# Stick-breaking attention of four heads: one pipeline of 48 blocks in place of four pipelines of 12

## The chip, the cores and the metric

The kernel runs on one core of a Trainium2 chip, in 32-bit floating point throughout. The metric is the device time of one execution in microseconds (us), as a median over runs. Engines are named as in the profile: PE is TensorE's matmul, PEld its weight load, DVE is VectorE, ACT is ScalarE, POOL is GpSimd and SP is SyncE, which here only issues transfers.

## What is computed

The program is three transformer-like blocks in a row over 1024 positions of width 1024. The change touches one part of the second block, the stick-breaking attention of four heads of width 64:

```python
def stick_breaking_attention(q, k, v):
    """A[t,s] = beta[t,s] * prod_{s<j<t} (1 - beta[t,j]), s < t, beta = sigmoid(q.k/sqrt(d))."""
    ...
        z = jnp.einsum('bhtd,bhsd->bhts', qb, kb).astype(jnp.float32) * scale
        causal = s_idx < t_idx
        log_beta = jax.nn.log_sigmoid(z)
        log_one_minus = jnp.where(causal, jax.nn.log_sigmoid(-z), 0.0)
        tail = lax.cumsum(log_one_minus, axis=3, reverse=True) - log_one_minus
        weights = masked_exp(causal, log_beta + tail)
        outs.append(jnp.einsum('bhts,bhsd->bhtd', weights, vb.astype(jnp.float32)))
    ...
a_out = stick_breaking_attention(...)
y_a = merge_heads(a_out) * jax.nn.silu(a_g.astype(jnp.float32))
```

Beside it, the same stage computes 12 tiles of the block's input projection (`proj = x @ w_in`), which have nothing to do with the attention and fill TensorE's time between its steps.

## The kernel before

The stage is the function `stick_breaking` (lines 1852 to 2188). Scores are held with keys on the partitions and 512 queries in a row. A head has two groups of 512 queries and, per group, the key tiles of 128 that are at or before them, latest first: 4 and 8, so 12 blocks (`todo`, `NB`). A block on the diagonal covers only part of the 512 queries (`start`): the 12 blocks of a head are 128, 256, 384, 512, then again 128, 256, 384, 512 and four more times 512 columns wide.

A block n passes through these steps, named by the helper functions in the code:

- `score` (PE, lines 1977 to 1990): z = K Q, with the causal mask added by a matmul on diagonal tiles (L1985, L1986, L1989). It waits until DVE has made `lb` of block n-3 (the three buffers of z).
- `decay` (ACT, L2062, L2063): abs, then exp(-|z|).
- `logarithm` (ACT, L2071): ln(1 + e), which makes the softplus's smooth part.
- `soft` (DVE, L2114, L2116): `sp`, the softplus of z, then `lb`, the log of beta.
- `sum_up` (DVE, L2127, L2130): the running sum over the blocks so far.
- `tail` (PE, L2000, L2002, L2005): the sum over later keys, from `sp` and the running sum.
- `logw` (DVE, L2137): log weight = lb - tail.
- `weight` (ACT, L2078): exp of it. It waits for `logw` of its block and, since there are three weight buffers, for `values` of block n-3.
- `values` (PE, L2016): O += V w. The first block of a group also waits until DVE has taken O of the group before (`finish`).

ACT goes by groups of three blocks, since exp and ln stand in different tables and each switch is an ACT_TABLE_LOAD: three `decay`, the three `weight` of the group before, then three `logarithm`:

```python
for g in range(0, NB + 3, 3):
    for n in range(g, min(g + 3, NB)):
        decay(h, n)
    for n in range(max(g - 3, 0), g):
        weight(h, n)
    for n in range(g, min(g + 3, NB)):
        logarithm(h, n)
```

PE goes by positions. At position n of a head it issues `score` of block n+3, `tail` of block n, a quarter of a projection half-tile (`gate_quarter`, four matmuls, L1959; the last four positions of the last head have none), and `values` of block n-3. Before position 0 stand the scores of blocks 0 to 2; positions 12 to 14 hold `values` alone. Then the next head begins: this is the drained pipeline.

V comes in pairs of heads (`VT`); `turn` transposes half of a pair on PE (L1971) and `keep` copies it to the two V buffers on ACT (L2052). Since V of two heads is all there is room for, the pair for heads 2 and 3 is turned at the start of head 2, and `keep` waits for all `values` of head 1. At a head's start ACT also takes the sigmoid of the gate (L2085), POOL scales Q (L2186) and makes silu (L2188). DVE's `take` (L2157) copies a projection half-tile out of PSUM. On SP, `send` stores a head's output after DVE's second `finish` of that head, and `fetch` then loads Q, K and gate of the head two further on into the same buffers; SP also loads the projection's weights and stores its tiles.

What sets the order is this program order of each engine's queue, with semaphores between them; no scheduler moves anything.

Of the kernel before, what the change touches and what calls it, by code (L numbers as in the profile page):

```python
# [15 lines left out]
P = 128  # L16
T = 1024
HT = 512
# [1348 lines left out]
HD = 64  # L1367
# [484 lines left out]
def stick_breaking(nc, q, k, v_pairs, gate, y, H, ident, later, ones, before, act_in, w, out):  # L1852
# [13 lines left out]
    with Stage(nc, "stick") as r:  # L1866
# [4 lines left out]
        V = [r.sb(f"v{s}", [P, KD, HD]) for s in range(2)]  # L1871
# [40 lines left out]
        with nc.Block() as block:  # L1912
# [33 lines left out]
            def _(pe):  # L1946
# [29 lines left out]
                for i in range(H // 2):  # L1976
                    def score(h, s, n):
                        g, b = todo[n]
                        z, q_ = Z[n % 3], Q[s][:, g * HT:(g + 1) * HT]
                        keys = K_[s][:, b * P:(b + 1) * P]  # L1980

                        pe.wait_ge(lb_ready, done(h, n - 3))
                        a = start(n)
                        if diagonal(n):
                            nc.tensor.matmul(z[:, a:a + P], keys, q_[:, a:a + P], start=True, stop=False)  # L1985
                            mm = nc.tensor.matmul(z[:, a:a + P], ident[:, :], before[:, :], start=False, stop=True)  # L1986
                            a += P
                        if a < HT:
                            mm = nc.tensor.matmul(z[:, a:], keys, q_[:, a:], start=True, stop=True)  # L1989
                        mm.then_inc(z_ready, 1)  # L1990

                    def tail(h, n):

                        pe.wait_ge(sp_ready, done(h, n))
                        pe.wait_ge(logw_ready, done(h, n - 2))
                        a, t, s_ = start(n), TL[n % 2], soft_[n % 3]

                        e = a + P if diagonal(n) else a
                        if e > a:
                            mm = nc.tensor.matmul(t[:, a:e], later[:, :], s_[:, a:e], start=True, stop=True)  # L2000
                        if e < HT:
                            nc.tensor.matmul(t[:, e:], later[:, :], s_[:, e:], start=True, stop=False)  # L2002

                            pe.wait_ge(run_ready, done(h, n - 1))
                            mm = nc.tensor.matmul(t[:, e:], ones[:, :], run[(n - 1) % 3][:, e:], start=False, stop=True)  # L2005
                        mm.then_inc(tail_ready, 1)

                    def values(h, s, n):
                        g, b = todo[n]
                        pe.wait_ge(w_ready, done(h, n))  # L2010
                        if first(n):

                            pe.wait_ge(y_ready, y_done(h, g) - 1)

                        a = 0 if first(n) else start(n)
                        nc.tensor.matmul(O[:, a:], V[s][:, b, :], weights(n)[:, a:], start=first(n), stop=b == 0)\  # L2016
                          .then_inc(pv_done, 1)

                    for s in range(2):
                        h = i * 2 + s  # L2020
                        if s == 0:
                            turn(i, 0)
                        pe.wait_ge(loaded[s], (i + 1) * 48)
                        pe.wait_ge(q_scaled, h + 1)
                        for n in range(3):
                            score(h, s, n)
                        for n in range(NB + 3):
                            if n + 3 < NB:
                                score(h, s, n + 3)
                            if n < NB:  # L2030
                                tail(h, n)
                            if n == 1 and s == 0:
                                turn(i, 1)
                            m = STICK_AHEAD + 4 * STICK_SHARE * h + n
                            if n < 4 * STICK_SHARE and m < 4 * STICK_TILES:
                                gate_quarter(m)
                            if n == 3:
                                pe.wait_ge(v_ready, 2 * i + 2)
                            if n >= 3:
                                values(h, s, n - 3)  # L2040

            @block.scalar
            def _(act):
                ach = Chain(act, act_own)
                act.wait_ge(padded, 1)
                act.sem_inc(w_ready, 3)
                def keep(i, half):
                    act.wait_ge(v_turned, 2 * i + half + 1)
                    if half == 0:
                        act.wait_ge(pv_done, done(2 * i, -1))  # L2050
                    for s in range(2):
                        ins = nc.scalar.activation(V[s][:, half * (KD // 2):(half + 1) * (KD // 2), :],  # L2052
                                                   TV[:, :, s * HD:(s + 1) * HD], ACT.Copy)
                    ins.then_inc(v_ready, 1)

                for i in range(H // 2):

                    def decay(h, n):

                        act.wait_ge(z_ready, h * NB + n + 1)  # L2060
                        a, e = start(n), E_[n % 3]
                        ach.step(nc.scalar.activation(e[:, a:], Z[n % 3][:, a:], ACT.Abs))  # L2062
                        nc.scalar.activation(e[:, a:], e[:, a:], ACT.Exp, scale=-1.0).then_inc(exp_ready, 1)  # L2063

                    def logarithm(h, n):

                        act.wait_ge(exp_ready, h * NB + n + 1)

                        act.wait_ge(lb_ready, done(h, n - 3))
                        a = start(n)  # L2070
                        nc.scalar.activation(L[n % 3][:, a:], E_[n % 3][:, a:], ACT.Ln, bias=1.0).then_inc(log_ready, 1)  # L2071

                    def weight(h, n):
                        act.wait_ge(logw_ready, done(h, n))

                        act.wait_ge(pv_done, done(h, n - 3))
                        a = start(n)
                        nc.scalar.activation(weights(n)[:, a:], lb[n % 3][:, a:], ACT.Exp).then_inc(w_ready, 1)  # L2078

                    for s in range(2):  # L2080
                        h = i * 2 + s
                        if s == 0:
                            keep(i, 0)
                        act.wait_ge(loaded[s], (i + 1) * 48)
                        nc.scalar.activation(SG[s][:, :], G[s][:, :], ACT.Sigmoid).then_inc(sig_ready, 1)  # L2085
                        for g in range(0, NB + 3, 3):
                            for n in range(g, min(g + 3, NB)):
                                decay(h, n)
                            for n in range(max(g - 3, 0), g):
                                weight(h, n)  # L2090
                            for n in range(g, min(g + 3, NB)):
                                logarithm(h, n)
                            if g == 0 and s == 0:
                                keep(i, 1)

            @block.vector
            def _(dve):
# [8 lines left out]
                for i in range(H // 2):  # L2106
                    def soft(h, n):
                        z, Ln, s_, l_, a = Z[n % 3], L[n % 3], soft_[n % 3], lb[n % 3], start(n)
                        dve.wait_ge(log_ready, h * NB + n + 1)

                        dve.wait_ge(tail_ready, done(h, n - 3))
                        dve.wait_ge(w_ready, done(h, n - 3))

                        nc.vector.scalar_tensor_tensor(s_[:, a:], z[:, a:], 0.0, Ln[:, a:], ALU.max, ALU.add)\  # L2114
                          .then_inc(sp_ready, 1)
                        nc.vector.scalar_tensor_tensor(l_[:, a:], z[:, a:], 0.0, Ln[:, a:], ALU.min, ALU.subtract)\  # L2116
                          .then_inc(lb_ready, 1)

                    def sum_up(h, n):

                        a, s_ = start(n), soft_[n % 3]
                        e = a + P if diagonal(n) else a
                        dve.wait_ge(sp_ready, done(h, n))

                        dve.wait_ge(tail_ready, done(h, n - 2))
                        if e > a:
                            ins = nc.vector.tensor_copy(run[n % 3][:, a:e], s_[:, a:e])  # L2127
                        if e < HT:
                            dve.wait_ge(run_ready, done(h, n - 1))
                            ins = nc.vector.tensor_tensor(run[n % 3][:, e:], run[(n - 1) % 3][:, e:], s_[:, e:], ALU.add)  # L2130
# [1764 lines left out]
```

## Time and profile before

| | us |
|---|---|
| median of 3 runs | 5443.0 (5442.29 to 5450.13) |
| the profiled execution, its own time | 5437.8 |
| its span | 5435.9 |
| PE busy | 4848.3 (89%) |
| DVE busy | 2699.4 (50%) |
| ACT busy | 1042.0 (19%) |
| the stage of the change, from its first to its last instruction on PE and DVE | 2085.5 to 2504.3 |

The span runs from the first to the last instruction of the profiled execution; its own time has 1.9 us more around it. Times in the rows below are us from the span's start. A row of the timeline gives start, duration, engine, line, operation, out<-in with partitions x elements, how often, and in brackets how long the engine sat idle before and what ended that. Matmuls in 32 bits appear as two records each, so "x8" is four of them. PE's ends are modelled and overlap the next start a little.

### The profile page before, as it was taken

What the parts mean: (1) busy time and instruction counts of PE and PEld (TensorE: products, weight loads), DVE (VectorE), ACT (ScalarE), POOL (GpSimd) and SP (SyncE); (2) the same over time, 40 slices, a digit from 0 to 9 for tenths busy, and PEclk for the clock granted to TensorE, in tenths of its full rate; (3) what the DMA queues carried; (4) which work ended last, traced back from release to release, by engine and by line L of the source; (5) the groups of instructions that cost most, each with busy time, mean ns of one, the idle gap of its engine ahead of it and who ended that gap; (6) DMA issues with size and microseconds to landing.
All of it is one profiled execution on the core that took longest, in us unless ns stands there. A gap on an engine that the chain in (4) does not pass through costs nothing. (4 is left out here: it accounts for less than half of the span.)

```text
span 5435.9 us, 43521 instructions
## 1 busy us (share of the span) xinstructions
PE 4848.3 (89%) x16224; PEld 2483.1 (46%) x16224; DVE 2699.4 (50%) x3760; ACT 1042.0 (19%) x1548; POOL 356.0 (7%) x242
## 2 busy tenths in 40 slices
PE   8988787899999898888977869988999988999996
PEld 3434443344444343343643324435888843444442
DVE  6545643735555431223534342554344355756767
ACT  1003331100001002343221110223334321110101
POOL 0014401000000000001220000000000010000000
PEclk9999998999999898888989989997999989999998
DMA  2221202211111222112122022444121021111112
GB/s 98 80 100 35 82 35 97 78 39 47 47 39 62 81 84 60 43 34 81 55 94 102 16 81 100 158 146 106 36 52 48 20 101 63 41 45 47 43 43 77
DMA packets 191861, 366.19 MB, mean 67 GB/s; under 512 B 102975, under 2 KB 104527, under 8 KB 190888
## 3 DMA queue, kind: packets, MB, share of 16 engines
q1 hardware_dynamic: 175576, 319.39, 17.5%
q0 software_dynamic: 8016, 29.36, 1.5%
q10 hardware_dynamic: 8064, 14.68, 0.7%
q8 instruction: 131, 2.15, 0.2%
q14 instruction: 74, 0.61, 0.0%
HBM read 264.65 MB, written 98.73 MB: 67 GB/s over the span
## 5 line engine op out<-in xcount | busy, mean ns | idle before, releaser
L157 PE MATMUL mlp_bank<-mlp_u,mlp_s 128*128 128x512 f32 x864 | 380.6, 596 | 5.4 <-DVEq L241 5.4
L157 PE MATMUL p_bank<-p_t,p_s 128*128 128x512 f32 x720 | 315.9, 595 | 3.6 <-DVEq L681 3.6
L157 PE MATMUL mlp_bank<-mlp_u,mlp_w 128*128 128x512 f32 x648 | 289.8, 597 | 15.3 <-DVEq L558 15.3
L157 PE MATMUL mlp_bank<-mlp_x,mlp_s 128*128 128x512 f32 x608 | 273.3, 592 | 0.0
L157 PEld LDWEIGHTS mlp_bank<-mlp_u,mlp_s 128*128 128x128 f32 x864 | 165.5, 192 | 215.8 <-issue 212.9
L2962 PE MATMUL rwin_half<-in_h,rwin_w 128*128 128x512 f32 x512 | 230.4, 609 | 21.7 <-DMA rwin_w<-in_w_in 10.9
L221 ACT ACTIVATE mlp_p<-mlp_bank 128x512 f32<-128x512 f32 x70 | 41.4, 591 | 953.3 <-PE mlp_bank L157 929.2
L157 PEld LDWEIGHTS p_bank<-p_t,p_s 128*128 128x128 f32 x720 | 137.1, 191 | 178.1 <-issue 176.3
L157 PEld LDWEIGHTS mlp_bank<-mlp_u,mlp_w 128*128 128x128 f32 x648 | 123.4, 191 | 172.4 <-issue 153.7
L231 DVE TENSOR_TENSOR mlp_sum_u<-mlp_bank,mlp_p 128x512 f32<-128x512 f32 x70 | 48.4, 692 | 307.3 <-PE mlp_bank L157 306.1
L1959 PE MATMUL stick_tile<-stream_x,stick_fw 128*128 128x512 f32 x384 | 187.3, 634 | 13.8 <-DMA stick_fw<-in_w_in 13.0
L2384 PE MATMUL lin_tile<-stream_x,lin_w 128*128 128x512 f32 x384 | 178.4, 613 | 13.4 <-DMA lin_w<-in_w_in 8.1
L157 PEld LDWEIGHTS mlp_bank<-mlp_x,mlp_s 128*128 128x128 f32 x608 | 115.5, 190 | 145.4 <-issue 140.2
L157 PE MATMUL mlp_bank<-tail_z,mlp_w 128*128 128x512 f32 x352 | 157.4, 600 | 13.1 <-DMA mlp_w<-in_w_up 13.1
L2962 PEld LDWEIGHTS rwin_half<-in_h,rwin_w 128*128 128x128 f32 x512 | 99.2, 195 | 151.3 <-issue 125.5
L221 ACT ACTIVATE p_p<-p_bank 128x512 f32<-128x512 f32 x30 | 17.9, 597 | 736.3 <-PE p_bank L157 736.3
L157 PE MATMUL mlp_bank<-tail_z,mlp_s 128*128 128x512 f32 x352 | 158.2, 592 | 0.0
L462 ACT ACTIVATE mlp_cv<-mlp_raw,mlp_taps 128x1024 f32<-128x1024 f32 x44 | 54.6, 1240 | 455.4 <-DVEq L477 455.4
L157 PE MATMUL mlp_bank<-mlp_x,mlp_w 128*128 128x512 f32 x304 | 136.7, 592 | 0.0
L1959 PEld LDWEIGHTS stick_tile<-stream_x,stick_fw 128*128 128x128 f32 x384 | 79.0, 210 | 105.0 <-issue 100.6
L3582 DVE TENSOR_REDUCE mix_st<-mix_s 128x1 f32<-128x128 f32 (+3 forms) x64 | 48.5, 757 | 139.0 <-PE mix_s L3423 138.9
L2384 PEld LDWEIGHTS lin_tile<-stream_x,lin_w 128*128 128x128 f32 x384 | 71.7, 194 | 95.9 <-issue 83.5
(684 smaller groups left out, 8640.8 us busy)
## 6 DMA issues: line engine op xcount, KB each, us to landing
mlp_w<-in_w_up SPq DMA_DIRECT2D x76, 512.0 KB, 4.2
proj<-p_ev SPq DMA_DIRECT2D x38, 512.0 KB, 2.6
p_w<-in_w_in SPq DMA_DIRECT2D x36, 512.0 KB, 5.9
mlp_w<-in_w_down SPq DMA_DIRECT2D x32, 512.0 KB, 4.6
first_w<-in_w_in SPq DMA_DIRECT2D x24, 512.0 KB, 5.9
p_w<-in_w_out SPq DMA_DIRECT2D x24, 512.0 KB, 5.9
hgnx_merge_g<-proj SPq DMA_DIRECT2D x8, 1536.0 KB, 7.5
mlp_w<-in_w_down SPq DMA_DIRECT2D x24, 384.0 KB, 3.6
```

The source lines that it names most:

```text
L157: mm = nc.tensor.matmul(self.bank[product - 1][:, :], lhs[:, p, :], rhs(name, p), start=p == 0, stop=p == kp - 1)
L221: nc.scalar.activation(self.p1[:, :], self.bank[0][:, :], ACT.Copy).then_inc(self.copied, 1)
L231: ch.step(nc.vector.tensor_tensor(self.u[:, :], p6, self.p1[:, :], ALU.add))
L462: nc.scalar.activation(cv[i][:, :], raw[i][:, :], ACT.Identity, bias=t[:, 3:4], scale=t[:, 2:3])\
L1959: mm = nc.tensor.matmul(tile_acc[:, :], fw[t % 2][:, k * P:(k + 1) * P], act_in[:, k, e * HT:(e + 1) * HT], start=k == 0, stop=k == KD - 1)
L2384: mm = nc.tensor.matmul(tile_acc[h][:, :], W[t % 2][:, k * P:(k + 1) * P], act_in[:, k, h * HT:(h + 1) * HT], start=k == 0, stop=k == KD - 1)
L2962: mm = nc.tensor.matmul(half_acc[h][:, :], W[t % 2][:, k * P:(k + 1) * P], act_in[:, k, h * HT:(h + 1) * HT], start=k == 0, stop=k == KD - 1)
L3582: ch.step(nc.vector.tensor_reduce(m, S[:, 0:w], AX.X, ALU.max))
```

## The change

The loops over pairs, heads and blocks become one loop over 48 blocks (`at`, head and block by `divmod(at, NB)`) on PE, ACT and DVE. Semaphore counts were already running over all heads (`done(h, n)`), so the waits of each step stay as they are. V gets a buffer for each head, and the pair of heads 2 and 3 is turned in the middle of head 1. The second `finish` of a head moves to block 3 of the next head on DVE.

```diff
-        V = [r.sb(f"v{s}", [P, KD, HD]) for s in range(2)]
+        V = [r.sb(f"v{h}", [P, KD, HD]) for h in range(H)]
...
+                turn(0, 0)
+                for at in range(H * NB + 3):
+                    if at == 0:
+                        begin(0)
                         for n in range(3):
-                            score(h, s, n)
-                        for n in range(NB + 3):
-                            if n + 3 < NB:
-                                score(h, s, n + 3)
-                            if n < NB:
-                                tail(h, n)
-                            if n == 1 and s == 0:
-                                turn(i, 1)
...
+                            score(0, 0, n)
+                    h, n = divmod(at + 3, NB)
+                    if h < H:
+                        if n == 0:
+                            begin(h)
+                        score(h, h % 2, n)
+                    h, n = divmod(at, NB)
+                    if h < H:
+                        tail(h, n)
+                    if at == 1:
+                        turn(0, 1)
+                    if h % 2 and n in (4, 7) and h + 1 < H:
+                        turn((h + 1) // 2, n // 7)
+                    if STICK_AHEAD + at < 4 * STICK_TILES:
+                        gate_quarter(STICK_AHEAD + at)
+                    h, n = divmod(at - 3, NB)
+                    if at >= 3:
+                        if h % 2 == 0 and n == 0:
+                            pe.wait_ge(v_ready, h + 2)
+                        values(h, h % 2, n)
...
-                    if half == 0:
-                        act.wait_ge(pv_done, done(2 * i, -1))
...
+                for g in range(0, H * NB + 3, 3):
+                    h, n = divmod(g, NB)
+                    if n == 0 and h < H:
+                        act.wait_ge(loaded[h % 2], (h // 2 + 1) * 48)
+                        nc.scalar.activation(SG[h % 2][:, :], G[h % 2][:, :], ACT.Sigmoid).then_inc(sig_ready, 1)
+                    for at in range(g, min(g + 3, H * NB)):
+                        decay(*divmod(at, NB))
+                    for at in range(max(g - 3, 0), g):
+                        weight(*divmod(at, NB))
+                    for at in range(g, min(g + 3, H * NB)):
+                        logarithm(*divmod(at, NB))
...
+                    if h and n == 3:
+                        finish(h - 1, (h - 1) % 2, 1)
...
```

`begin(h)` holds the two waits for the head's loads and its scaled Q. POOL's and SP's code is unchanged.

Three places show how the order moves. The first is PE at position 9 of head 0, the last full group of the head (`stick_z0` with `stick_q1` is block 0 of head 1). Before:

```order
L2016 MATMUL stick_o<-stick_w2,stick_v0 64x256
L2002 MATMUL stick_tl1<-stick_sp0,sb_later 128x512
L2005 MATMUL stick_tl1<-stick_run2,main_ones 128x512
L1959 MATMUL stick_tile<-stream_x,stick_fw1 128x512 x4
L2016 MATMUL stick_o<-stick_w0,stick_v0 64x384
```

Now:

```order
L2015 MATMUL stick_o<-stick_w2,stick_v0 64x256
L1984 MATMUL stick_z0<-stick_q1,stick_k1 128x128
L1985 MATMUL stick_z0<-sb_before,main_ident 128x128
L2001 MATMUL stick_tl1<-stick_sp0,sb_later 128x512
L2004 MATMUL stick_tl1<-stick_run2,main_ones 128x512
L1959 MATMUL stick_tile<-stream_x,stick_fw1 128x512 x4
L2015 MATMUL stick_o<-stick_w0,stick_v0 64x384
```

The score of the next head's block 0 now stands ahead of the tail of block 9; before, no score stood at this position.

The second is PE at positions 2 and 3 of head 1, where the second group of a head begins. Before:

```order
L1985 MATMUL stick_z2<-stick_q1,stick_k1 128x128
L1986 MATMUL stick_z2<-sb_before,main_ident 128x128
L1989 MATMUL stick_z2<-stick_q1,stick_k1 128x128
L2000 MATMUL stick_tl0<-stick_sp2,sb_later 128x128
L2002 MATMUL stick_tl0<-stick_sp2,sb_later 128x256
L2005 MATMUL stick_tl0<-stick_run1,main_ones 128x256
L1959 MATMUL stick_tile<-stream_x,stick_fw0 128x512 x4
L1985 MATMUL stick_z0<-stick_q1,stick_k1 128x128
```

Now:

```order
L1984 MATMUL stick_z2<-stick_q1,stick_k1 128x128
L1985 MATMUL stick_z2<-sb_before,main_ident 128x128
L1988 MATMUL stick_z2<-stick_q1,stick_k1 128x128
L1999 MATMUL stick_tl0<-stick_sp2,sb_later 128x128
L2001 MATMUL stick_tl0<-stick_sp2,sb_later 128x256
L2004 MATMUL stick_tl0<-stick_run1,main_ones 128x256
L1959 MATMUL stick_tile<-stream_x,stick_fw0 128x512 x4
L2015 MATMUL stick_o<-stick_w2,stick_v0 64x512
L1984 MATMUL stick_z0<-stick_q1,stick_k1 128x128
```

The values of head 0's block 11 now stand between the quarter and the next score; before, all values of head 0 lay ahead of head 1's first score.

The third is ACT from the last logarithm of head 0 to the first logarithm of head 1, a piece of it. Before:

```order
L2071 ACTIVATE stick_L2<-stick_e2 128x512
L2078 ACT_TABLE_LOAD
L2078 ACTIVATE stick_w0<-stick_lb0 128x512
L2078 ACTIVATE stick_w1<-stick_lb1 128x512
L2078 ACTIVATE stick_w2<-stick_lb2 128x512
L2085 ACT_TABLE_LOAD
L2085 ACTIVATE stick_sg1<-stick_g1 64x1024
L2062 ACTIVATE stick_e0<-stick_z0 128x128
```

Now:

```order
L2065 ACTIVATE stick_e2<-stick_e2 128x384
L2080 ACTIVATE stick_w0<-stick_lb0 128x512
L2080 ACTIVATE stick_w1<-stick_lb1 128x512
L2080 ACTIVATE stick_w2<-stick_lb2 128x512
L2073 ACT_TABLE_LOAD
L2073 ACTIVATE stick_L0<-stick_e0 128x128
L2073 ACTIVATE stick_L1<-stick_e1 128x256
L2073 ACTIVATE stick_L2<-stick_e2 128x384
```

The last three weights of head 0 now stand behind the decays of head 1's blocks 0 to 2 and directly ahead of their logarithms, and no longer have a table load of their own.

## Rows read from the trace of the kernel before

**Rows 1.** Busy time by engine (us, count), granted clock: the whole stage.
```profile
2085.52:2504.27 418.75, 368.17 (x928) 161.97 (x928) 115.03 (x248) 149.28 (x244) 20.37 (x8) 0.89 0.13 40
```

**Rows 2.** Waits of the stage: who for whom; us, times, longest.
```profile
ACT stick_w L2078 <- PE stick_o L2016: 56.0, 14, 5.7
...
PE stick_tl L2002 <- DVE stick_sp L2114: 13.9, 4, 3.5
```

**Rows 3.** As Rows 1, pause to pause: four groups of head 1, two of head 2.
```profile
2210.53:2232.75 22.22, 18.95 (x54) 9.64 (x54) 5.20 (x16) 10.53 (x21) 2.76 (x1) 0.85 0.14 33
2232.75:2255.41 22.66, 21.62 (x59) 9.57 (x58) 5.12 (x15) 5.63 (x10) 0.00 (x0) 0.92 0.14 46
2255.41:2281.56 26.15, 22.70 (x52) 9.54 (x52) 8.90 (x17) 9.15 (x14) 0.00 (x0) 0.93 0.11 41
2281.56:2313.27 31.71, 28.27 (x68) 11.78 (x68) 9.44 (x15) 10.02 (x15) 0.21 (x1) 0.89 0.16 48
2313.27:2338.49 25.22, 19.88 (x58) 10.29 (x58) 5.40 (x16) 12.99 (x26) 4.89 (x2) 0.80 0.11 25
2338.49:2359.45 20.96, 19.92 (x59) 8.83 (x58) 5.12 (x15) 5.64 (x10) 0.00 (x0) 1.00 0.14 50
```

**Rows 4.** Timeline, all engines: the pause before the third group of head 1.
```profile
2255.50 0.42 ACT L2078 ACTIVATE stick_w<-stick_lb 128x256 f32<-128x256 f32 x1 [3.17 <-PE stick_o L2016]
...
2257.23 1.56 ACT L2071 ACTIVATE stick_L<-stick_e 128x384 f32<-128x384 f32 x3
2257.78 0.56 DVE L2114 SCALAR_TENSOR_TENSOR stick_sp<-stick_z,stick_L 128x384 f32<-128x384 f32 x1 [6.14 <-ACT stick_L L2071]
2258.26 0.55 DVE L2116 SCALAR_TENSOR_TENSOR stick_lb<-stick_z,stick_L 128x384 f32<-128x384 f32 x1
...
2258.86 1.12 PE L1989 MATMUL stick_z<-stick_q,stick_k 64*128 64x512 f32 x2 [3.46 <-DVE stick_lb L2116]
```

**Rows 5.** The same before the fourth group of head 1.
```profile
2281.66 0.63 ACT L2078 ACTIVATE stick_w<-stick_lb 128x512 f32<-128x512 f32 x1 [3.79 <-PE stick_o L2016]
...
2283.60 1.67 ACT L2071 ACTIVATE stick_L<-stick_e 128x512 f32<-128x512 f32 x3
2284.26 0.69 DVE L2114 SCALAR_TENSOR_TENSOR stick_sp<-stick_z,stick_L 128x512 f32<-128x512 f32 x1 [5.98 <-ACT stick_L L2071]
2284.87 0.68 DVE L2116 SCALAR_TENSOR_TENSOR stick_lb<-stick_z,stick_L 128x512 f32<-128x512 f32 x1
2285.00 2.08 PE L2002 MATMUL stick_tl<-stick_sp,sb_later 128*128 128x512 f32 x2 [3.45 <-DVE stick_sp L2114]
```

**Rows 6.** The same at the start of head 1, and PE's first wait in head 2.
```profile
2212.92 1.03 ACT L2071 ACTIVATE stick_L<-stick_e 128x128 f32<-128x128 f32 x3
2213.26 0.29 DVE L2114 SCALAR_TENSOR_TENSOR stick_sp<-stick_z,stick_L 128x128 f32<-128x128 f32 x1 [5.36 <-ACT stick_L L2071]
2213.47 0.28 DVE L2116 SCALAR_TENSOR_TENSOR stick_lb<-stick_z,stick_L 128x128 f32<-128x128 f32 x1
...
2213.80 0.79 PE L1985 MATMUL stick_z<-stick_q,stick_k 64*128 64x128 f32 x2 [3.28 <-DVE stick_lb L2116]
...
2318.61 0.79 PE L1985 MATMUL stick_z<-stick_q,stick_k 64*128 64x128 f32 x2 [5.34 <-DVE stick_lb L2116]
```

**Rows 7.** The same before the second group of head 1.
```profile
2229.95 0.52 ACT L2078 ACTIVATE stick_w<-stick_lb 128x384 f32<-128x384 f32 x1 [0.54 <-DVE stick_lb L2137]
...
2233.79 0.49 PE L1985 MATMUL stick_z<-stick_q,stick_k 64*128 64x128 f32 x2 [1.04 <-DVE stick_lb L2116]
```

**Rows 8.** As Rows 1, pause to pause: two of eight pieces of the later merge stage.
```profile
2876.40:2889.70 13.30, 10.56 (x24) 4.48 (x24) 6.12 (x5) 2.76 (x1) 0.00 (x0) 1.00 0.42 148
...
2903.00:2919.40 16.40, 13.64 (x25) 5.61 (x24) 6.13 (x5) 2.76 (x1) 0.00 (x0) 0.79 0.33 120
```

**Rows 9.** Timeline: POOL's scaling of Q for head 2, after its load.
```profile
2214.94 2.76 POOL L2186 TENSOR_SCALAR stick_q<-stick_q 64x1024 f32<-64x1024 f32 x1 [4.82 <-DMA stick_g<-proj]
```

**Rows 10.** Timeline, ACT: the table load at the end of head 0.
```profile
2191.98 1.28 ACT L2078 ACT_TABLE_LOAD   x1 [8.63 <-PE stick_o L2016]
```

More of the change, by code:

```diff
@@ new lines, in values, with begin @@
+                def values(h, s, n):
+                    g, b = todo[n]
+                    pe.wait_ge(w_ready, done(h, n))
+                    if first(n):
+                        pe.wait_ge(y_ready, y_done(h, g) - 1)
+                    a = 0 if first(n) else start(n)
+                    nc.tensor.matmul(O[:, a:], V[h][:, b, :], weights(n)[:, a:], start=first(n), stop=b == 0)\
+                      .then_inc(pv_done, 1)
+                def begin(h):
+                    pe.wait_ge(loaded[h % 2], (h // 2 + 1) * 48)
+                    pe.wait_ge(q_scaled, h + 1)
@@ L2054, in keep @@
                     ins.then_inc(v_ready, 1)
[L2056 to L2094, printed above, removed]
@@ new lines, in weight @@
+                def weight(h, n):
+                    act.wait_ge(logw_ready, done(h, n))
+                    act.wait_ge(pv_done, done(h, n - 3))
+                    a = start(n)
+                    nc.scalar.activation(weights(n)[:, a:], lb[n % 3][:, a:], ACT.Exp).then_inc(w_ready, 1)
+                keep(0, 0)
+                for g in range(0, H * NB + 3, 3):
[9 more added lines that the diff above has]
+                        logarithm(*divmod(at, NB))
+                    if g == 0:
+                        keep(0, 1)
+                    if h % 2 and n in (3, 6) and h + 1 < H:
+                        keep((h + 1) // 2, n // 6)
@@ new lines, in take @@
+                def take(half):
+                    t, e = divmod(half, 2)
+                    if half >= 2 * STICK_TILES:
+                        return
+                    dve.wait_ge(half_done, half + 1)
+                    if t >= 2 and e == 0:
+                        dve.wait_ge(ev_sent[t % 2], 16 * (t // 2))
+                    nc.vector.tensor_copy(ev[t % 2][:, e * HT:(e + 1) * HT], tile_acc[:, :]).then_inc(half_taken, 1)
+                for half in range(STICK_AHEAD // 2):
+                    take(half)
@@ new lines, in _ @@
+                for at in range(H * NB):
+                    h, n = divmod(at, NB)
+                    soft(h, n)
+                    if at and at % 2 == 0:
+                        take(STICK_AHEAD // 2 + at // 2 - 1)
+                    if h and n == 3:
+                        finish(h - 1, (h - 1) % 2, 1)
+                    sum_up(h, n)
+                    if n % 3:
+                        logw(h, n - 1)
+                    if n % 3 == 2:
+                        logw(h, n)
+                    if n == 7:
+                        finish(h, h % 2, 0)
```

181 lines of the change are left out of this document (71 added, 110 removed).

## The prediction

> **What bounds the kernel now.** I read the whole stage first: busy time by engine and the granted clock. PE is busy 368.17 of 418.75 us, DVE 115.03, ACT 149.28, and the clock is 0.89 [rows 1]. So PE sets the stage's length, and the change leaves PE's matmuls as they are, in number and in shape. What it can move is the 50.6 us in which PE stands still, and what the lower clock after such a pause costs. The stage is alone on its core between two barriers, so its gain or loss is the kernel's.
>
> The timeline then shows where PE stands still. Each head has four pauses, one for each of its groups of three blocks. In head 1 they are 3.28, 1.04, 3.46 and 3.45 us [rows 4 to 7]; head 3 has the same, and heads 0 and 2 have 5.34 in place of the 3.28 [rows 6]. The four heads sum to 49.1; the other 1.5 is at the stage's start and in small gaps.
>
> The pauses inside a head have one cause, and it is not the drain. Follow the third group: `values` ends on PE, and only then does ACT begin the `weight` of the group's last block. The bracket says PE's L2016 released it, and so it was 14 times in the stage [rows 2, 4]. Behind that weight stand, on ACT, the table load and `logarithm`, then on DVE `sp` and `lb`, and on `lb` waits PE's next `score`. `values` is the last thing PE does at its position, so while this chain runs PE has nothing else. The group of rows after it shows the same with a `tail` that waits for `sp` [rows 5]. The wait is the one for a free weight buffer: weight n waits for values n-3.
>
> The two cheap pauses of a head are those where this wait is absent. At a head's start the chain is only the first decay, table load and logarithm: 3.28. Before the second group, weight 2 was released by DVE's log weight, not by PE, since all values of the head before were long done [rows 7]; the chain ran beside the quarter of projection, and 1.04 was left. The drain bought that.
>
> **The change part by part.** *Position 9 of heads 0 to 2.* A score now stands ahead of the tail. It waits for `lb`, the tail waited for `sp` alone, and `lb` begins 0.61 us after `sp` [rows 5]. So each of these pauses grows from 3.45 to about 4.06: +0.6, three times, **+1.8**.
>
> *Start of heads 1 to 3.* The first three scores, the sigmoid and the decays of the next head now lie beside the quarters of the last group, where ACT is idle most of the time (10.02 busy in 31.71 [rows 3]). The pause does not vanish: the weight of block 11 now stands ahead of the next logarithm and waits for values 8. From the rows: 0.10 from the end of values (PE's idle 3.46 before 2258.86 begins at 2255.40) to the weight at 2255.50 [rows 4], 1.94 from a 512-wide weight to the first logarithm [rows 5], then 0.34 to `sp`, 0.21 to `lb` and 0.33 to PE for a 128-wide block [rows 6]. That is 2.92 where 3.28, 5.34 and 3.28 stood: **-3.2**.
>
> *Second group of heads 1 to 3.* Weight 2 now waits for values 11 of the head before, which PE issues behind the quarter. Take the pause of the third group, 3.46, and put this group's widths in. The weight has 384 columns for 256, 0.52 for 0.42 [rows 4, 7]. The next block has 512 for 384: 0.66 for 0.55 from logarithm to `sp`, 0.61 for 0.48 on to `lb`, and 0.68 for 0.55 in `lb` itself [rows 4, 5]. Sum 3.46 + 0.10 + 0.11 + 0.13 + 0.13 = 3.93 in place of 1.04: +2.9, three times, **+8.7**.
>
> Together PE stands still 7.3 us longer.
>
> *The clock.* After a pause the granted clock is low for a while. Its price is roughly PE's busy time in the piece times what the clock lacks to 1. The third and fourth group of head 1 give 22.70 x 0.07 = 1.6 and 28.27 x 0.11 = 3.1; the second shows it directly, 21.62 busy at 0.92 against 19.92 at 1.00 in head 2, 1.7 [rows 3]. The head starts give 18.95 x 0.15 = 2.8, and 4.0 in head 2, at most, since part of the low stretch falls into the pause [rows 3]; for the three I take 9.0. Of the 1.04 pauses, that of head 1 cost 1.7 and that of head 2 nothing; I count 1.7 for the three. So 10.7 goes. In its place come three pauses of 3.93, for which I take 2.8, near the upper of 1.6 and 3.1 as they are longer than both, and three of 2.92. For these the nearest rows pull apart. The merge stage pauses 13.30 - 10.56 = 2.74 in its pieces, which last 13.30 at clock 1.00 but once 16.40 at 0.79 [rows 8], so 0 to 3.1; the same place in the stage paid up to 2.8 after 3.28. I take the middle, 1.7. New: 3 x 2.8 + 3 x 1.7 = 13.5, so **+2.8**. Between the ends, 4.8 and 18.6, it is -5.9 to +7.9.
>
> *What costs nothing.* The two transposes and four copies of V for heads 2 and 3 move from head 2's start into head 1; PE's time for them is the same, and ACT has room. The second `finish` of a head, one DVE multiplication, moves three blocks on. With it, on SP, move the store of y and the loads of Q, K and gate two heads on, and POOL's scaling. PE needs that Q six positions later, two groups, 22.22 + 22.66 or some 44 us [rows 3]. Before, it was scaled 7.2 us after head 1's first scores ended (2210.53 to 2217.7 [rows 3, 9]). The projection's weights are fetched ahead of these on SP, two tiles early. If this cover were gone, `begin` would hold PE.
>
> *Table loads.* Three of ACT's disappear, one per head boundary, 1.28 us each. In head 0 ACT had waited 8.63 us for PE before the load [rows 10], while PE went on with tail and quarter: not on the path, so 0. The Trainium skill (ScalarE: Activation LUTs, Rules for kernel authors) says to do all of one table set before switching and to budget 2.7 us a switch. By its price the three would give 8.1 us back if they lay on the path; the trace has 1.28.
>
> **Sum.** 1.8 - 3.2 + 8.7 + 2.8 = +10.1 us, 0.19%. The profiled execution, 5437.8 in all, would become 5447.9. The median of the runs shown lies 5.2 above it, so I forecast a median of 5453. With the clock's ends, +1.4 to +15.2, the forecast's own range is 5444 to 5459. About 0.2%, 10.9 us, can be told from no change in this kernel, so slower starts at 5453.9 and faster ends at 5432.1.
>
> **The rivals.** *The drain was the cost (faster).* If the pipeline ran through, the three head starts would lose their pauses whole, 11.9 us, and 9.0 of clock with them, while the second group stayed at 1.04: 5443.0 - 20.9 + 1.8 = 5424. It decides on one thing: that weights 11 and 2 are released by the log weight, under the quarter, and not by values. For it speaks that the head starts in fact go from 5.34 to less; against it the bracket of every full group [rows 4, 5]. 6%.
>
> *The second group stays cheap.* If only the head starts go to 2.92 and weight 2 finds its values done, the stillness changes by 1.8 - 3.2 = -1.4 and the clock by 5.1 - 9.0 = -3.9: 5438. The order speaks against it, since values 11 now stand behind the quarter. 12%.
>
> *The table loads count.* Then 3 x 1.28 come off the forecast: 5449. That is the rule of the Trainium skill named above, as a mechanism: ACT late at the boundary, PE waiting for it. No PE wait at the drain is in the trace. 5%.
>
> *A late Q.* The loads issued after the moved `finish` hold PE at `begin` of heads 2 and 3. It would take more than 44 us from there; at one pause of 5 us each and its clock, 5453 + 16 = 5469. 4%.
>
> **How the numbers follow.** The forecast has 73%. Its centre is 0.9 below the bound for slower and its clock term spreads by some 7 either way, so I give it a little less than half on each side; with the late Q, slower is 0.42. The early weights and a share of the second rival give faster 0.09. The rest, 0.49, is within 0.2%. The likeliest time is 5453. For 8 in 10 the range goes from 5440, which takes in the table loads and most of the cheap second group with run scatter, to 5461, the upper end with 2 us of scatter.
>
> **What would show it.** Right: PE has 16 pauses still; before score 15, 27 and 39 some 2.9 us, before score 18, 30 and 42 some 3.9, at position 9 of heads 0 to 2 some 4.1, all ended by `lb`; PE's stillness in the stage near 58 us; ACT's L2080 released by PE's L2015 at each group; three table loads fewer. Wrong: pauses at head starts under 1 us, second-group pauses near 1, a wait of PE for POOL or a load, or a busy PE time in the stage that moves by more than 8 us, which would put the clock term outside its bounds.

## The result and the profile after

Median after 5452.96 us (20 runs, 5445.20 to 5467.22), before 5442.73 (20 runs, 5436.68 to 5450.18): ratio 1.0018, 95% interval 1.0011 to 1.0025. The kernel became 10.2 us slower; the forecast was 10.1. At 0.18% that lies just inside the 0.2% which the prediction counted as no change, though the interval excludes 1: with so many runs the loss can be told.

The page of after, its span and busy times:

```profile
span 5451.8 us, 43516 instructions
## 1 busy us (share of the span) xinstructions
PE 4856.2 (89%) x16224; PEld 2486.0 (46%) x16224; DVE 2700.3 (50%) x3760; ACT 1038.0 (19%) x1545; POOL 356.0 (7%) x242
```

As many matmuls as before, three ACT instructions fewer (the table loads), and a longer span. In the windows of after (stretch and its length, then busy us and count of PE, PEld, DVE, ACT and POOL, granted clock, DMA share, GB/s) the first row answers to [rows 1], the others, pause to pause from position 9 of head 0 to position 9 of head 1, to [rows 3]:

```profile
2083.06:2513.88 430.82, 372.60 (x928) 164.17 (x928) 114.50 (x248) 144.97 (x241) 20.38 (x8) 0.89 0.13 39
...
2178.28:2207.03 28.75, 24.61 (x59) 10.63 (x58) 8.15 (x13) 10.53 (x16) 2.34 (x1) 0.88 0.00 0
2207.03:2231.11 24.08, 21.15 (x61) 9.75 (x60) 5.49 (x16) 7.34 (x14) 0.00 (x0) 0.93 0.13 44
2231.11:2258.63 27.52, 23.59 (x62) 10.95 (x62) 6.01 (x16) 8.85 (x16) 2.77 (x1) 0.88 0.28 76
2258.63:2286.88 28.25, 24.79 (x56) 10.32 (x56) 8.90 (x17) 9.59 (x16) 0.00 (x0) 0.88 0.11 38
```

The stage grew from 418.75 to 430.82 us, by 12.1. Of this 4.4 is PE's busy time for the same 928 records, and 7.6 is PE standing still: 430.82 - 372.60 = 58.2, where 50.6 stood. The mean granted clock, 0.89 in both stages, doesn't show where the 4.4 comes from. Added up from the granted clock in the two traces, 83.2 us of PE's busy time lie under the lower level of 1.2 GHz in after and 76.1 in before, where more of the low clock fell into the pauses. At half speed these 7.1 us make some 3.5 of the 4.4; the other 0.9 stays open. The rest of the two profiled executions differs by another 3.8 us (5017.1 to 5021.0), in stages that the change doesn't touch; a single pair of profiles is no closer than that.

Where PE stands still: the timeline of after, PE's pauses from position 9 of head 0 to that of head 2, and the last one.

```profile
2182.42 0.76 PE L1984 MATMUL stick_z<-stick_q,stick_k 64*128 64x128 f32 x2 [4.14 <-DVE stick_lb L2118]
...
2209.95 0.49 PE L1984 MATMUL stick_z<-stick_q,stick_k 64*128 64x128 f32 x2 [2.92 <-DVE stick_lb L2118]
...
2235.04 0.72 PE L1984 MATMUL stick_z<-stick_q,stick_k 64*128 64x128 f32 x2 [3.94 <-DVE stick_lb L2118]
...
2262.09 1.74 PE L1988 MATMUL stick_z<-stick_q,stick_k 64*128 64x512 f32 x2 [3.46 <-DVE stick_lb L2118]
...
2291.01 0.77 PE L1984 MATMUL stick_z<-stick_q,stick_k 64*128 64x128 f32 x2 [4.13 <-DVE stick_lb L2118]
...
2318.86 0.49 PE L1984 MATMUL stick_z<-stick_q,stick_k 64*128 64x128 f32 x2 [2.92 <-DVE stick_lb L2118]
...
2343.95 0.49 PE L1984 MATMUL stick_z<-stick_q,stick_k 64*128 64x128 f32 x2 [3.93 <-DVE stick_lb L2118]
...
2397.42 0.76 PE L1984 MATMUL stick_z<-stick_q,stick_k 64*128 64x128 f32 x2 [4.13 <-DVE stick_lb L2118]
...
2499.42 2.07 PE L2001 MATMUL stick_tl<-stick_sp,sb_later 128*128 128x512 f32 x2 [3.54 <-DVE stick_sp L2116]
```

Every group still pauses, though no head drains any more, and all but the last end on `lb`. A head start is 2.92, its second group 3.94, its third 3.46, position 9 4.13. Before it was 3.28 or 5.34, 1.04, 3.46 and 3.45 [rows 4 to 7].

What fills the new 3.94: the timeline of after, all engines, ahead of the score at 2235.04 shown above. It answers to [rows 7].

```profile
2230.03 1.07 PE L2015 MATMUL stick_o<-stick_w,stick_v 128*64 128x512 f32 x2
...
2231.20 0.52 ACT L2080 ACTIVATE stick_w<-stick_lb 128x384 f32<-128x384 f32 x1 [4.44 <-PE stick_o L2015]
...
2231.74 1.28 ACT L2073 ACT_TABLE_LOAD   x1
2233.04 1.14 ACT L2073 ACTIVATE stick_L<-stick_e 128x512 f32<-128x512 f32 x3
...
2233.70 0.69 DVE L2116 SCALAR_TENSOR_TENSOR stick_sp<-stick_z,stick_L 128x512 f32<-128x512 f32 x1 [6.43 <-ACT stick_L L2073]
...
2234.31 0.68 DVE L2118 SCALAR_TENSOR_TENSOR stick_lb<-stick_z,stick_L 128x512 f32<-128x512 f32 x1
```

The same weight of 384 columns that DVE's log weight released before [rows 7] now waits 4.44 us for PE's `values`; the table load, the logarithm, `sp` and `lb` come behind it, and PE has nothing left at that position. The waits of after say the same of the whole stage (who for whom; us, times, longest), as [rows 2] did:

```profile
ACT stick_w L2080 <- PE stick_o L2015: 53.8, 15, 4.4
...
PE stick_z L1984 <- DVE stick_lb L2118: 39.4, 11, 5.3
```

### The profile page after: what moved, and what is told of

Read it like the earlier page. It is cut to its first block and busy times, and to the rows that moved or that the text cites. A ratio compares the mean times of both kernels' runs of the same rounds, so it can differ in the third digit from the quotient of the medians.

```text
span 5451.8 us, 43516 instructions
## 1 busy us (share of the span) xinstructions
PE 4856.2 (89%) x16224; PEld 2486.0 (46%) x16224; DVE 2700.3 (50%) x3760; ACT 1038.0 (19%) x1545; POOL 356.0 (7%) x242
## 5 line engine op out<-in xcount | busy, mean ns | idle before, releaser
L157 PE MATMUL mlp_bank<-mlp_u,mlp_w 128*128 128x512 f32 x648 | 291.0, 599 | 15.4 <-DVEq L558 15.4
L1959 PE MATMUL stick_tile<-stream_x,stick_fw 128*128 128x512 f32 x384 | 186.7, 633 | 13.0 <-DMA stick_fw<-in_w_in 12.2
L2384 PEld LDWEIGHTS lin_tile<-stream_x,lin_w 128*128 128x128 f32 x384 | 71.7, 194 | 95.8 <-issue 83.2
```

Of the source, the lines that this page charges most:

```text
L157: mm = nc.tensor.matmul(self.bank[product - 1][:, :], lhs[:, p, :], rhs(name, p), start=p == 0, stop=p == kp - 1)
L1959: mm = nc.tensor.matmul(tile_acc[:, :], fw[t % 2][:, k * P:(k + 1) * P], act_in[:, k, e * HT:(e + 1) * HT], start=k == 0, stop=k == KD - 1)
L2384: mm = nc.tensor.matmul(tile_acc[h][:, :], W[t % 2][:, k * P:(k + 1) * P], act_in[:, k, h * HT:(h + 1) * HT], start=k == 0, stop=k == KD - 1)
```

## The experiments

Theory A, that of the prediction: three weight buffers tie weight n to values n-3; with `values` last at its position, this puts a chain from ACT over DVE to PE into every group, and the drain had let the first two groups of each head escape it. Rival B: the loss comes from what else the change moves (position 9's tail behind the score, the order of PE's work, the table loads, or V and Q). If A holds, taking the buffers' wait away must remove the pauses of all groups but the first two of head 0 and the last of the stage, and the pipeline without drain must then be the faster of the two. The kernels before ran beside these with medians of 5442.96 (12 runs) and 5443.66 (13 runs); ratios are to them.

### Six weight buffers in the changed kernel

```diff
-        E_, L, soft_, lb, W, run = ([r.sb(f"{n}{s}", [P, HT]) for s in range(3)] for n in ("e", "L", "sp", "lb", "w", "run"))
+        E_, L, soft_, lb, run = ([r.sb(f"{n}{s}", [P, HT]) for s in range(3)] for n in ("e", "L", "sp", "lb", "run"))
+        W = [r.sb(f"w{s}", [P, HT]) for s in range(6)]
...
-            return first_w[todo[n][0]] if first(n) else W[n % 3]
+            return first_w[todo[n][0]] if first(n) else W[n % 6]
...
-                    act.wait_ge(pv_done, done(h, n - 3))
+                    if h * NB + n >= 6:
+                        act.wait_ge(pv_done, done(h, n - 6))
```

> The one pipeline of 48 blocks with six weight buffers in place of three, so that a weight waits for the values of six blocks back. If the pauses come from the weight's wait for values three blocks back, behind the quarter of projection: every pause from the third group of head 0 on shrinks from 2.9 to 4.1 us to under 1 us, only 5.3, 1.0 and the last 3.5 stay; PE stands still some 18 us in the stage in place of 57.5, and with the clock the median comes to 5390 to 5400, clearly faster than both kernels. If the pauses are ACT's own doing (table load and batches of three, whatever the buffers): pauses as before, about 5453. If only the drain at a head's end costs time: no change against the one pipeline, about 5453.

Measured: 5378.5 us (5377.16 to 5381.66), ratio 0.9881 [0.9866, 0.9896]; 74 us less than the change alone. Windows of this kernel, the stage and a stretch of it:

```profile
2086.13:2441.79 355.66, 341.08 (x928) 148.45 (x928) 114.36 (x248) 144.56 (x241) 20.38 (x8) 0.97 0.16 47
...
2176.53:2239.36 62.83, 62.01 (x180) 27.77 (x180) 20.01 (x47) 26.54 (x47) 5.10 (x2) 1.00 0.17 50
```

Its timeline, at position 9 of head 0:

```profile
2173.28 0.63 ACT L2082 ACTIVATE stick_w<-stick_lb 128x512 f32<-128x512 f32 x1 [0.45 <-DVE stick_lb L2141]
...
2177.32 0.46 PE L1985 MATMUL stick_z<-stick_q,stick_k 64*128 64x128 f32 x2 [0.79 <-DVE stick_lb L2120]
...
2179.74 3.60 PE L1960 MATMUL stick_tile<-stream_x,stick_fw 128*128 128x512 f32 x8
```

And its waits, the only large one that `stick_w` has left:

```profile
ACT stick_w L2082 <- DVE stick_lb L2141: 12.8, 14, 2.9
```

The weight is now released by the log weight, and what was a pause of 4.14 is 0.79. PE's stillness in the stage fell from 58.2 to 14.6 us. The other 31.5 us of the 75.2 are PE's busy time, 372.60 to 341.08 for the same matmuls in the same order: with the pauses goes the low clock behind them. It is 1.00, the upper level of 2.4 GHz, through the second row's 62.83 us. The time is 11.5 us below the expected range: more pause went than expected, and more clock came back. This carries A: the wait for a free weight buffer makes the pauses.

### The same six buffers in the kernel before

The same edit, applied to the kernel that drains at each head.

> The kernel before, drained after each head, with six weight buffers. Buffer theory: the third and fourth group's pauses (3.45 each) go under 1 us, head starts keep 3.3 and 5.3 and the second group 1.0, so PE stands still some 31 us in place of 50 and the time is about 5443 - 20 - 12 of clock = 5411; slower than the one pipeline with six buffers by 12 to 20 us, which is then what draining costs. ACT's own doing, or a drain that is the only cost: about 5443.

Measured: 5402.39 us (5395.94 to 5407.37), ratio 0.9928 [0.9914, 0.9941]. Its windows, the stage:

```profile
2086.73:2465.77 379.04, 351.61 (x928) 154.34 (x928) 114.68 (x248) 148.86 (x244) 20.37 (x8) 0.93 0.15 45
```

Its timeline, the starts of heads 1 and 2:

```profile
2205.05 0.79 PE L1986 MATMUL stick_z<-stick_q,stick_k 64*128 64x128 f32 x2 [3.28 <-DVE stick_lb L2118]
...
2297.48 0.79 PE L1986 MATMUL stick_z<-stick_q,stick_k 64*128 64x128 f32 x2 [5.34 <-DVE stick_lb L2118]
```

Here the drain's own price can be read. The groups inside a head have lost their long pauses (only the stage's last, 3.54, stays), and the head starts keep 3.28 and 5.34 to the hundredth [rows 6]. The time is 8.6 us below the expected 5411. The four kernels make a square of medians:

| | three weight buffers | six |
|---|---|---|
| drained at each head | 5442.7 | 5402.4 |
| one pipeline of 48 | 5453.0 | 5378.5 |

Joining the heads costs 10 us with three buffers and gains 24 with six, somewhat more than expected of it. That the edit's sign depends on the buffers fits A, and no form of B that charges the joined order for itself.

### The values ahead of the quarter

In the changed kernel PE's quarter of projection goes behind `values`; buffers stay at three.

```diff
-                    if STICK_AHEAD + at < 4 * STICK_TILES:
-                        gate_quarter(STICK_AHEAD + at)
...
                         values(h, h % 2, n)
+                    if STICK_AHEAD + at < 4 * STICK_TILES:
+                        gate_quarter(STICK_AHEAD + at)
```

> The one pipeline with three weight buffers, but the values of block n-3 are issued ahead of the quarter of projection in place of behind it. Buffer theory: the weight is released some 3.5 us earlier and its chain of about 4 us runs beside the quarter, pauses under 1 us, about the same as six buffers: 5390 to 5400. If it needs more buffers, not an earlier release, or if ACT is the limit: about 5453.

Measured: 5383.94 us (5381.55 to 5384.81), ratio 0.9891 [0.9876, 0.9906]. Its windows, the stage:

```profile
2084.72:2447.35 362.63, 348.52 (x928) 146.99 (x928) 113.99 (x248) 144.56 (x241) 20.38 (x8) 0.97 0.15 46
```

Its timeline, position 9 of head 0 and the quarter there:

```profile
2176.11 0.46 PE L1984 MATMUL stick_z<-stick_q,stick_k 64*128 64x128 f32 x2 [0.60 <-DVE stick_lb L2118]
...
2179.42 3.70 PE L1959 MATMUL stick_tile<-stream_x,stick_fw 128*128 128x512 f32 x8
```

The wait for the buffer is still in the program, but it now ends a quarter (3.6 us) earlier than PE's work at that position, and the chain runs under the quarter. So it isn't the number of buffers as such that cost, it is that their release was the last thing PE did. PE stands still 14.1 us, no more than with six buffers, but it is busy 7.4 us longer. The clock can't be the cause: 17.1 us of its busy time lie under the lower level, 18.2 with six buffers. So the order of the matmuls has a price of its own, which a later experiment meets again. The time is 6.1 us below the expected range.

### Buffers of their own for the second groups

Only the waits across the head boundary are taken away: blocks 1 and 2 of a head get buffers of their own, so a head's first three weights no longer wait for values 9 to 11 of the head before. The wait of weight 2 for values 11 is the one that holds PE.

```diff
+        early = [r.sb(f"early{s}", [P, HT]) for s in range(2)]
...
+            if n in (1, 2):
+                return early[n - 1]
...
-                    act.wait_ge(pv_done, done(h, n - 3))
+                    if n > 2:
+                        act.wait_ge(pv_done, done(h, n - 3))
+                    elif h:
+                        act.wait_ge(pv_done, done(h - 1, n))
```

> The one pipeline in which blocks 1 and 2 of each head have weight buffers of their own, so that the weights of a head's first three blocks find their buffer free. Buffer theory: only the pauses before the second group of heads 1 to 3 go, from 3.93 to under 1.1 us; all others stay at 2.9, 3.46 and 4.1. PE stands still some 9 to 11 us less, and with the clock the median is 5434 to 5440, that is, the change's whole loss against the drained kernel comes from these three places. Rival, the loss comes from the moved scores or from transfers at the head boundary: about 5453.

Measured: 5429.97 us (5421.57 to 5436.04), ratio 0.9975 [0.9964, 0.9986]. Its windows, the stage, then the former first two groups of head 1 as one piece:

```profile
2086.41:2493.27 406.86, 360.18 (x928) 158.25 (x928) 114.69 (x248) 144.96 (x241) 20.38 (x8) 0.92 0.14 41
...
2210.35:2254.81 44.46, 41.51 (x123) 19.02 (x122) 11.58 (x32) 16.19 (x30) 2.76 (x1) 0.96 0.24 71
```

Its timeline, where PE's pause before the second group of head 1 was (no bracket, no wait):

```profile
2233.35 1.07 PE L2018 MATMUL stick_o<-stick_w,stick_v 128*64 128x512 f32 x2
2234.45 0.49 PE L1987 MATMUL stick_z<-stick_q,stick_k 64*128 64x128 f32 x2
```

This wait is worth 23 us of the median, more than the change lost: without it, the pipeline of 48 beats the kernel before by 13. The pauses before the second groups of heads 1 to 3 went to 0.03, the others stayed. The stage is 24.0 us shorter, of which 11.5 are stillness and 12.4 busy time; the clock again gave back more than I had priced, and the time is 4.0 us below the expected range.

### The tail ahead of the score

For the +1.8 of position 9, and for B: PE's `tail(n)` goes ahead of `score(n+3)`, so that it waits for `sp` alone.

```diff
+                    h, n = divmod(at, NB)
+                    if h < H:
+                        tail(h, n)
                     h, n = divmod(at + 3, NB)
                     if h < H:
...
-                    h, n = divmod(at, NB)
-                    if h < H:
-                        tail(h, n)
```

> The one pipeline with three weight buffers, and at each position the tail of block n ahead of the score of block n+3. The tail waits for sp alone, which is 0.6 us ahead of lb. If the first term of the sum is right, the pauses at position 9 of heads 0 to 2 go from 4.13 back to about 3.5, ended by sp, and where the tail is wide enough to cover lb the others lose some 0.5 each too: PE stands still 4 to 8 us less, median 5443 to 5450. Rival, the score's place does not matter, since what PE wins at the pause it waits for again behind the tail: 5453.

Measured: 5460.02 us (5455.4 to 5470.78), ratio 1.0036 [1.0023, 1.0049]. The expectation missed. Its windows, the stage:

```profile
2083.32:2520.30 436.98, 384.75 (x928) 161.03 (x928) 112.37 (x248) 145.11 (x241) 20.39 (x8) 0.89 0.13 39
```

Its timeline, position 9 of head 0 and the next position's quarter:

```profile
2183.92 2.08 PE L2001 MATMUL stick_tl<-stick_sp,sb_later 128*128 128x512 f32 x2 [3.45 <-DVE stick_sp L2117]
...
2195.66 3.70 PE L1959 MATMUL stick_tile<-stream_x,stick_fw 128*128 128x512 f32 x8
```

The quarter at the same place in the timeline of after:

```profile
2194.62 3.60 PE L1959 MATMUL stick_tile<-stream_x,stick_fw 128*128 128x512 f32 x8
```

The pauses did shrink, as expected: position 9 to 3.45, ended by `sp`, and the stillness from 58.2 to 52.2 us, although the stage's last pause grew from 3.54 to 4.89. But PE is busy 12.2 us longer. Position 10, which runs at full clock in both, shows where: from the start of its first matmul to that of the next position it takes 7.80 us here (2192.50 to 2200.30) and 7.60 in after (2191.55 to 2199.15). In the order of the change score stands behind `values`, which also uses 64 of the 128 rows or columns, and the quarter behind `tail`, where both use all; here score stands between tail and quarter, and each step is to the other kind. That is 0.2 us at each of some 44 positions, at most about 9 of the 12 us. The clock has the rest: the mean is 0.89 in both, but 92.2 us of PE's busy time lie under the lower level here and 83.2 in after, 4.5 us at half speed, which leaves 7.7 for the order. Why more work fell under the lower level, though the pauses are shorter, stays open.

### V kept per head in the kernel before

The change also gives each head its own V buffer, so that V for heads 2 and 3 is turned early. This part alone, in the drained kernel, in a single run:

```diff
-        V = [r.sb(f"v{s}", [P, KD, HD]) for s in range(2)]
+        V = [r.sb(f"v{h}", [P, KD, HD]) for h in range(H)]
...
-                        if s == 0:
-                            turn(i, 0)
+                        if h == 0:
+                            turn(0, 0)
...
+                            if s == 1 and n in (4, 7) and h + 1 < H:
+                                turn(i + 1, n // 7)
```

> The kernel before, drained, with the change's V alone: a buffer for each head and the second pair turned in the middle of head 1. Head 2's first pause goes from 5.34 to 3.28 as in heads 1 and 3, the other pauses stay; 2 to 3 us faster than before, which one look cannot tell by time but the pauses show. If instead V's place or ACT's copies in head 1 hold something up, a pause in head 1 grows.

Measured: 5432.81 us in one run, among runs of before from 5431.98 to 5454.17, so the time alone tells nothing. Its windows, the stage:

```profile
2083.73:2500.49 416.76, 368.22 (x928) 162.02 (x928) 114.77 (x248) 149.19 (x244) 20.37 (x8) 0.89 0.13 40
```

Its timeline, the start of head 2:

```profile
2315.73 0.80 PE L1985 MATMUL stick_z<-stick_q,stick_k 64*128 64x128 f32 x2 [3.28 <-DVE stick_lb L2118]
```

The 5.34 at head 2's start [rows 6] becomes 3.28: the 2.06 between them was the turning and copying of V. The stage is 2.0 us shorter and PE's busy time is unchanged, so in this pair of profiles these 2 us of the pause had cost no clock, where the prediction had charged head 2's start 1.2 more than head 1's.

### Six buffers, and the quarters moved to where nothing covers

With six buffers two long pauses are left, 5.35 at the stage's start and 3.54 at its end, where no quarter covers the chain. Of the four quarters issued up front, one goes behind head 0's first scores and one to the end.

```diff
-STICK_AHEAD = 4
+STICK_AHEAD = 3
...
-                for m in range(STICK_AHEAD):
+                for m in range(2):
...
                             score(0, 0, n)
+                        gate_quarter(2)
...
-                    if at and at % 2 == 0:
-                        take(STICK_AHEAD // 2 + at // 2 - 1)
+                    if at % 2:
+                        take((at + 1) // 2)
```

> The one pipeline with six weight buffers, where of the four quarters of projection ahead of the attention one goes into the first pause of head 0 (behind its first three scores) and one to the end (position 44). If PE's stillness and the clock after it are all that is left to win, the first pause goes from 5.35 to about 2 us and the last from 3.5 to under 1, 6 to 7 us, and 3 to 6 us of clock: 5366 to 5372, faster than six buffers alone. If quarters only move a pause elsewhere: 5378.

Measured: 5363.52 us (5361.21 to 5367.4), ratio 0.9854 [0.9836, 0.9872]: the fastest of all, 79 us below the kernel before, 89 below the change and 2.5 below the expected range. Its windows, the stage:

```profile
2085.26:2427.10 341.84, 335.08 (x928) 146.23 (x928) 119.10 (x248) 144.57 (x241) 20.40 (x8) 0.99 0.16 50
```

Its timeline, the first score that PE waits for:

```profile
2104.33 0.49 PE L1985 MATMUL stick_z<-stick_q,stick_k 64*128 64x128 f32 x2 [1.71 <-DVE stick_lb L2121]
```

PE stands still 6.8 us of the 341.84, at a clock of 0.99; the pause at the start is 1.71, and the one at the end is gone. PE's own work is what is left of the stage.

## Why the prediction was right

*Position 9.* Taken +0.6 three times; measured 4.14, 4.13 and 4.13 for 3.45, so +2.1 in place of +1.8. As said, the score waits for `lb` where the tail had waited for `sp`.

*Head starts.* Taken 2.92 at each, -3.2; measured 2.92 three times. The chain put together from rows of three other places was exact, though three times 2.92 for 3.28, 5.34 and 3.28 makes -3.1 and not -3.2.

*Second groups.* Taken 3.93; measured 3.94, 3.93 and 3.94, +8.7 as forecast. This term gave the change its sign, and the kernel with buffers of its own for these blocks shows it directly: without the wait, 5430.0.

*Stillness.* +7.3 forecast, +7.6 measured; 58 us forecast in all, 58.2 measured.

*The clock.* +2.8 forecast, +4.4 measured in PE's busy time, inside the ends of -5.9 and +7.9. By the rule of the prediction, busy time times what the mean clock lacks, the pieces behind 2.92 have 21.15 x 0.07 = 1.5 (taken 1.7) and those behind 3.94 have 23.59 x 0.12 = 2.8 (taken 2.8). That rule spreads the low clock evenly over pause and work. The windows of after show where it lies, behind head 1's 2.92 and behind its 3.94:

```profile
2211.25:2214.66 3.41, 3.41 (x7) 1.60 (x6) 1.60 (x6) 2.51 (x3) 0.00 (x0) 0.50 0.92 312
2235.15:2241.98 6.83, 6.83 (x14) 3.93 (x15) 1.43 (x5) 0.00 (x0) 0.00 (x0) 0.50 0.68 154
```

In both stretches PE works throughout at 0.50, and heads 2 and 3 have the same 3.41 and 6.83. At half speed that is 1.7 us behind each 2.92, as taken, and 3.4 behind each 3.94 in place of 2.8. Counted in this way the six new pauses cost 15.4 (taken 13.5), and the six that went had cost 10.3 (taken 10.7), so this term should have been +5.0. The quarters ahead of the attention took another 0.7 (the first 9.74 us for 9.02). Against that, the low clock took less from PE's work at the other places, among them third groups, whose pauses the change leaves alone and which differ by up to 1.7 us either way. So +4.4 lies near +2.8 in part by chance. What was counted for head 2's start was too much, as V per head showed.

*What was to cost nothing.* In the stage PE waits for a DMA once, at its start (12.2 us for the projection's first weights, ahead of the attention), and nowhere for POOL: no late Q. The three table loads are gone, and the pauses came out as counted without any gain from them; the time alone couldn't tell, with a clock term this wide. By the 2.7 us a switch of the Trainium skill (ScalarE: Activation LUTs, Rules for kernel authors), an estimate of 8.1 us would have come back if they had lain on the path; nothing here shows that, since the loads that went lay beside PE's work [rows 10] while those inside the chain stayed (1.28 at 2231.74).

*The sum.* +10.1 against +10.2 is closer than the terms are known. The two profiles have +12.1 for the stage and +3.8 elsewhere, together 15.9, which is also the difference of their spans; the medians of 20 runs have 10.2. The mechanism and the sizes of the pauses are shown; the agreement to 0.1 us is luck. Two of the prediction's figures don't come out of its own terms: its upper end, 5443.0 + 15.2, is 5458 and not 5459, and the middle of 0 and 3.1, the price of a 2.92 pause, is 1.55 and not 1.7. Neither matters by more than 1 us.

*The rivals.* "The drain was the cost" was wrong for this kernel and right for the one with six buffers, where the drain costs 24 us: the forecast turned on which wait ends last, and that was read from the brackets of the full groups [rows 4, 5]. "The second group stays cheap" fell with the 3.94; "the table loads count" and "a late Q" with the rows above.

## What to carry to other kernels

Before pipelines are joined, look for the wait that returns in every period of one of them: a drain that looks like waste can be what resets it, and joining gains only once that wait is gone. The cure is either more buffers or an earlier release: put the work that frees a buffer ahead of the work that merely fills, so that the chain behind it has cover. And count with each pause of TensorE the slower matmuls behind it; here they cost some 0.7 us for each us of pause.

## What had not been expected of the hardware

*What the clock gives back.* With six buffers in place of three, PE's busy time for the same matmuls in the same order fell by 31.5 us for 43.6 us of pauses in the joined kernel, and by 16.6 for 23.1 in the drained one: 0.72 us for each us of pause, both times. With buffers of their own for the second groups it was 12.4 for 11.5. The prediction had priced single pieces at 1.7 and 2.8; that is near what one pause more cost, but where all go, pieces that ran at 0.88 to 0.93 run at 1.00. This is part of why the three kernels with six buffers, the one with the values first and the one with buffers of its own came out 2.5 to 11.5 us below what was expected. But 2.06 us off one pause that stays long (V per head) gave back nothing: 368.22 busy for 368.17.

*What to read in place of the mean clock.* Take from PE's busy time half of the part that lies under the lower level, added up from the traces. What is left is 330 to 332 us in before, in after and in the five kernels that keep these steps between the matmuls, though the part runs from 5.7 us (quarters moved) to 83.2 (after). So in this stage the low clock cost where PE worked; over a pause it cost nothing more.

*The order of matmuls.* At the upper level a quarter (four matmuls of 128x128 weights by 512) takes 3.60 us behind a tail, whose weights are 128x128 too, and 3.70 behind `values` or `score`, whose weights are 128x64 and 64x128. It is the weights' shape that goes with it: with the tail ahead of the score, six quarters at the upper level stand behind a score that ends with the mask's matmul, of 128x128 weights, and all six take 3.60. The first of them, in the timeline of that kernel:

```profile
2187.86 0.49 PE L1985 MATMUL stick_z<-sb_before,main_ident 128*128 128x128 f32 x2
2188.18 3.60 PE L1959 MATMUL stick_tile<-stream_x,stick_fw 128*128 128x512 f32 x8
```

Without the clock's part the two kernels with more such steps have 340.0 us (values first) and 338.7 (tail first) of PE's work where the others have 330 to 332: some 8 us for the order in each. The Trainium skill (TensorEngine Tiling (Array Packing), Key Properties) says that a change of tiling mode drains TensorE; that the step to other weights is such a change here no run shows, and why it costs 0.1 us stays open.
